# Storing the expert results from the sync engine's queue, three chunks behind the weights

**Profiler page.** How to read it: one execution, slowest core, us unless ns; L and a number is a source line. 1 busy time by engine, 2 the same in 40 slices (tenths; PEclk the granted TensorE clock), 3 DMA queues, 4 the chain that set the end, 5 groups by cost and what they waited for, 6 DMA issues and landing times. The chain is left out here.

```text
span 1987.8 us, 17890 instructions
## 1 busy us (share of the span) xinstructions
PE 1738.2 (87%) x7040; PEld 917.4 (46%) x7040; DVE 517.7 (26%) x1227; ACT 358.0 (18%) x768; POOL 19.2 (1%) x36
## 2 busy tenths in 40 slices
PE   6999859999999999579997888875999999999990
PEld 3444355444444444234446444435544444444440
DVE  2111161110111011233435899516110011101113
ACT  2000011111011111120002888401111111111111
POOL 0000000000000000100000000000000000000001
PEclk9999969999999999889996899996999999999995
DMA  5292108999999999351023000023799999999944
GB/s 169 64 358 97 46 1 325 403 406 399 396 408 393 402 404 396 126 162 62 21 64 127 1 1 1 1 92 134 303 404 409 397 394 415 388 407 401 396 188 145
DMA packets 115092, 482.36 MB, mean 243 GB/s; under 512 B 23472, under 2 KB 50096, under 8 KB 65072
## 3 DMA queue, kind: packets, MB, share of 16 engines
q1 hardware_dynamic: 102288, 455.55, 58.1%
q10 hardware_dynamic: 10400, 17.05, 2.4%
q0 software_dynamic: 2304, 8.39, 1.2%
HBM read 457.62 MB, written 23.33 MB: 242 GB/s over the span
## 5 line engine op out<-in xcount | busy, mean ns | idle before, releaser
L625 PE MATMUL ps<-raw,e_xT 128*64 128x512 f32 x2080 | 457.4, 592 | 1.4 <-ACT e_xT L665 1.4
L649 PE MATMUL ps<-raw,e_hT 128*64 128x512 f32 x1040 | 275.1, 678 | 33.6 <-DVE e_hT L702 33.6
L625 PEld LDWEIGHTS ps<-raw,e_xT 128*64 128x64 f32 x2080 | 148.6, 137 | 298.2 <-issue 296.4
L608 PE MATMUL ps<-e_pick,m_xhi 128*128 128x256 f32 x584 | 244.5, 419 | 22.2 <-DVE e_pick L689 22.2
L699 DVE TENSOR_TENSOR e_hid<-e_sg,ps 64x512 f32<-64x512 f32 x65 | 44.1, 679 | 742.3 <-ACT e_sg L672 742.3
L608 PE MATMUL ps<-e_pick,m_xlo 128*128 128x256 f32 x584 | 236.5, 405 | 0.0
L608 PEld LDWEIGHTS ps<-e_pick,m_xhi 128*128 128x128 f32 x584 | 196.4, 336 | 75.1 <-issue 52.7
L608 PEld LDWEIGHTS ps<-e_pick,m_xlo 128*128 128x128 f32 x584 | 197.5, 338 | 0.0
L342 PE MATMUL ps<-c_hT,raw 128*128 128x512 f32 x384 | 165.0, 592 | 2.3 <-DVE c_hT L228 2.3
L649 PEld LDWEIGHTS ps<-raw,e_hT 128*64 128x64 f32 x1040 | 77.7, 154 | 182.7 <-issue 140.2
L342 PEld LDWEIGHTS ps<-c_hT,raw 128*128 128x128 f32 x384 | 72.9, 190 | 93.8 <-issue 91.4
(11 more groups left out here) (234 smaller groups left out, 1300.1 us busy)
## 6 DMA issues: line engine op xcount, KB each, us to landing
raw<-in_expert_w_gate SPq DMA_DIRECT2D x130, 1024.0 KB, 8.4
raw<-in_expert_w_up SPq DMA_DIRECT2D x130, 1024.0 KB, 10.5
raw<-in_expert_w_down SPq DMA_DIRECT2D x130, 1024.0 KB, 7.9
slots_y<-e_ysb ACTq DMA_DIRECT2D x130, 128.0 KB, 6.9
raw<-in_conv_w_in SPq DMA_DIRECT2D x12, 1024.0 KB, 10.2
raw<-in_w_kv SPq DMA_DIRECT2D x6, 1024.0 KB, 6.8
c_wout<-in_conv_w_out SPq DMA_DIRECT2D x1, 4096.0 KB, 19.1
slots_y<-c_zero SPq DMA_DIRECT2D x8, 512.0 KB, 21.4
```

Of the source, the lines that this page charges most:

```text
L608: mm = pe.matmul(ps_x[n % 2][:, i * GS:(i + 1) * GS], x[:, t, 2 * kp + i::NK], pick[:, g % 2, t, :], start=(t == 0 and x is m.xhi), stop=( ...
L625: mm = pe.matmul(ps_gu[C - C * i:2 * C - C * i, :], xT[:, g % 2, k, u * C:(u + 1) * C], ring(m, slot)[:, kk * F:(kk + 1) * F], start=(k == ...
L649: mm = pe.matmul(ps_y[c % 2][n * C:(n + 1) * C, :], hT[:, 2 * h + kk, :], ring(m, slot)[:, kk * D + n * 512:kk * D + (n + 1) * 512], start ...
```

**Old kernel.**

| what | value |
|---|---|
| median of 3 runs | 2000.47 us (1997.76 to 2001.09) |
| profiled execution, its own time | 1989.83 us |
| its span | 1987.8 us |
| granted TensorE clock, mean | 0.928 of full speed |
| TensorE busy (matmul) | 1738.2 us, 87% |
| VectorE busy | 517.7 us, 26% |
| ScalarE busy | 358.0 us, 18% |
| share of 16 DMA engines, SyncE's queue (q1) | 58.1% for 455.55 MB |
| share of 16 DMA engines, ScalarE's queue (q10) | 2.4% for 17.05 MB |

**Reference program.**

```python
def hier_moe(h, w_rg, b_rg, w_re, b_re, w_gate, w_up, w_down):
    ...                                   # expert = the two experts of each token, weights = their shares
    xs = xf[row_tok].reshape(n_chunks, DISPATCH_ROWS, d)
    def run_chunk(args):
        xc, e = args
        return (jax.nn.silu(xc @ w_gate[e]) * (xc @ w_up[e])) @ w_down[e]
    ys = lax.map(run_chunk, (xs, chunk_exp)).reshape(n_rows, d)
    out = jax.ops.segment_sum(ys * row_w[:, None].astype(ys.dtype), row_tok, num_segments=n_tok)
```

**Patch.** The two store DMAs of a chunk leave ScalarE and are issued by SyncE, into the queue that carries the weights. For the fixed chunks from 3 on, SyncE issues the store of chunk c-3 between the second and the third weight piece of chunk c. After the pieces of chunk 31 it issues the stores of chunks 29, 30 and 31, and only then reads the overflow count. An overflow chunk's store comes right behind its own six pieces. Each store waits until its chunk has been evicted.

```diff
@@ act_step
             act.activation(ysb[:, c % 2, :], ps_y[c % 2][:], ACT.Copy).then_inc(s_yev, 1)
-            act.wait_ge(s_yev, c + 1)
-            for n in range(2):
-                act.dma_start(m.slots_y[c * C:(c + 1) * C, n * 512:(n + 1) * 512], ysb[n * C:(n + 1) * C, c % 2, :]
-                              ).then_inc(s_st[c % 2], 16)
@@ experts
+        def store_y(sp, c):
+
+            sp.wait_ge(s_yev, c + 1)
+            for n in range(2):
+                sp.dma_start(m.slots_y[c * C:(c + 1) * C, n * 512:(n + 1) * 512], ysb[n * C:(n + 1) * C, c % 2, :]
+                             ).then_inc(s_st[c % 2], 16)
+
@@ step of SyncE
                     for j in range(NPIECE):
                         sp.wait_ge(s_used, (c - 2) * NPIECE + j + 1)
                         load_piece(sp, m, L, c % 2 * NPIECE + j, e)
+                        if j == 1 and 3 <= c < E:
+                            store_y(sp, c - 3)
+                    if c >= E:
+                        store_y(sp, c)
+                if c == E - 1:
+                    for last in range(E - 3, E):
+                        store_y(sp, last)
```

**Predicted.** TensorE was taken to set the pace in the expert stages, with weights one chunk ahead. The sum was 12 us at the overflow chunk plus 2 us in layer 0, 14 us on 2000.5: 2014.5 us, range 2006 to 2023.

**Outcome.** New time over old: 1.0083, so slower.

With the change the kernel took 2013.83 us (median of 10 runs, 2006.59 to 2026.25), beside 1996.43 us of the kernel before on the same chip (10 runs, 1992.78 to 2001.09). The ratio is 1.0083, with a 95% interval of 1.0064 to 1.0103: about 16.6 us slower (12.8 to 20.6). The profiled execution took 2014.47 us, its span is 2012.7 us.

What follows compares the result with a forecast made beforehand.

Steps and rivals of the forecast that it cites:

- TensorE sets the pace of the stage, and the stores cost the same in either queue.: Expert stages: TensorE's chunk results come every 15.7 us, without waits for weights; stores are the same bytes in either queue.
- Taking the two issues a chunk off ScalarE is worth nothing.: ScalarE in the expert stages: it idles for most of each chunk, so two issues fewer gain nothing.
- The stores of the 32 fixed chunks wait for nothing: Fixed chunks: chunk c-3 is evicted before its store's turn, and its buffer is wanted a chunk later; no wait.
- The overflow chunk's pieces go out 3.7 us after the eviction of chunk 31 starts, and its gate and up products start 12 us late.: Layer 1's overflow chunk: pieces start about 1923, after the eviction at 1919.30; gate/up starts near 1931 instead of 1919.
- The second half of gate and up then waits again for weights, until some 5 us after the first starts.: Layer 1's overflow chunk: gate/up starts near 1931, and its second half waits again until 1936.
- The last eviction moves by 12 us.: Layer 1's overflow chunk: the last eviction moves from 1936.73 to about 1948, 12 us, all on the path.
- Layer 0's end grows by 2 us as SyncE reads the count after its last store.: End of layer 0's expert stage: SyncE loses its slack and reads the count after the last store; 2 us.
- Layer 1's end stays as it was.: End of layer 1's stage: TensorE's 20 us of leaving the overflow branches follow the last eviction, as before.
- The way to no loss: an idle spell lets the clock fall less often.: Idle before the overflow chunk: fewer clock dips, 1.7 us saved each; eight fewer bring 2001 us; same 0.08, faster 0.04.

**Why the prediction was right.**

The main cause of the measured 16.6 us (ratio 1.0083, 1.0064 to 1.0103) is one wait in program order. SyncE issues in order, and the change put the store of the last fixed chunk, 31, ahead of the weights of layer 1's overflow chunk. That store has to wait until chunk 31 is evicted, so the weights that used to be asked for a chunk early were not asked for until TensorE had nothing left to do. TensorE then waited 11.2 us for the first pieces, and its gate and up products took 1.6 us longer than in other chunks: 28.6 us between the last two evictions instead of 15.7 in an ordinary chunk at full clock. With that wait alone put into the kernel before, and no store moved, the time was 1.0058 of before (1.0031 to 1.0085), and 1.0073 (1.0044 to 1.0101) when the wait stood only in the overflow branch. With only the stores of chunks 0 to 28 moved it was 1.0007 (0.999 to 1.0024): no cost that the runs can tell from nothing.

The forecast was 14 us slower, 2014.5 us in a range of 2006 to 2023 us; measured were 16.6 us and 2013.83 us. That the two times lie only 0.7 us apart is partly luck: the forecast started from 2000.47 us, the median of three runs, while the ten runs beside the change gave 1996.43 us, and this difference hid that the cost itself was forecast some 2.6 us too small. Point by point:

- *TensorE sets the pace of the stage, and the stores cost the same in either queue.* Right. With only the stores of chunks 0 to 28 moved to the weights' queue, the time was 1.0007 of before and an ordinary gap between evictions 15.72 us, as before, although a store then took 8.7 us to land where it had taken 6.9. The Trainium skill, "DMA: Bandwidth & Descriptors", section "Issuing engines are not separate DMA queues", says that whichever engine issues them, DMAs run on the same 16 engines and interleave. This case's runs agree, in that ratio.
- *Taking the two issues a chunk off ScalarE is worth nothing.* Right: they took 1.1 us a chunk there, and the kernel that took those of chunks 0 to 28 away was no faster (1.0007).
- *The stores of the 32 fixed chunks wait for nothing.* Right for chunks 0 to 28 of each layer. The last ones do wait: with the overflow chunk's store, SyncE's queue had seven waits for an eviction, 81.6 us together. Only that of chunk 31 in layer 1, which holds back a load, shows as idle time of TensorE.
- *The overflow chunk's pieces go out 3.7 us after the eviction of chunk 31 starts, and its gate and up products start 12 us late.* Right: 3.5 us (1931.41 to 1934.90), and TensorE stood idle for 11.2 us.
- *The second half of gate and up then waits again for weights, until some 5 us after the first starts.* Right in what it took, though the wait itself did not show. The fourth piece landed 4.8 us after the first product (1947.4 and 1942.56). No second wait is recorded, because TensorE came out of its idle time at 0.54 of full clock for 3.5 us, near the 1.2 GHz level, and its first half lasted until just after that landing. The products took 8.6 us instead of 7.0; at full clock they would have waited for the piece and taken, by an estimate from the landing, some 8.4 us. With the wait alone put into the kernel before, the clock rose after fewer products, and there the second half was held up, by 0.3 us: the fourth piece landed at 1940.8, and the 17th product began at 1941.0. The Trainium skill's "TensorE: Matmul & The Clock Gate", section "Part 1: The HAM clock gate", tells of these two levels and says that activity releases the lower one. The trace agrees, with matmuls of up to 1112 ns after the idle time and 592 ns later.
- *The last eviction moves by 12 us.* Right: 28.6 us against the 17.4 of before is 11.2, and 12.9 against a chunk at full clock. The forecast's own two times, 1936.73 and 1948, lie 11.3 us apart and not 12. Before, the last chunk happened to be one with a stretch of lower clock, which the forecast did not take into account.
- *Layer 0's end grows by 2 us as SyncE reads the count after its last store.* Smaller: 6.7 instead of 5.3 us, with SyncE's wait for TensorE there down to 0.2 us. The end ran from the last eviction to the first gather of the combine. With SyncE only made to wait for chunk 31 before it read the count it took 5.5 us, and with the stores late but the count read first 5.7 us, so the 6.7 us came with both together. These are single executions.
- *Layer 1's end stays as it was.* It took 21.5 us and had taken 20.0; over the five other kernels, before included, it lay between 19.0 and 20.9 with the same code on TensorE, and SyncE still waited 13.7 us for TensorE there. What that 1.5 us is stays open.
- *The way to no loss: an idle spell lets the clock fall less often.* It did not happen: 23 gaps of about 17.4 us in the profiled execution before, 24 after.

The terms found in the trace, 12.9 in the overflow chunk and 1.35 at layer 0's end, make 14.3 us of the 16.6, inside the interval of 12.8 to 20.6. The kernel before had medians of 1999.91 and 1998.89 us in the later runs beside the experiments; the 1996.43 us beside the change is the lowest of the three. Not settled: with all stores in the weights' queue but the overflow pieces ahead of the last of them, the kernel was still at 1.0026 of before (1.0002 to 1.0049), and its trace shows no wait that would explain it.

**What to carry to other kernels.**

An engine that issues transfers in program order passes the wait of each on to all behind it: before a store is put into the queue that prefetches, look at the last iterations and at what follows the loop, where "some chunks behind" turns into "wait for the last one". Here the cost was not in the 58 store transfers a layer (chunks 0 to 28) that moved behind work long done, but in the store of chunk 31, placed ahead of the next prefetch. Where such a store must stay on that engine, issue the prefetches of what follows first, and the last stores after: in that order the gap was an ordinary 15.7 us again, and the kernel took 1.0026 of the time before (1.0002 to 1.0049).

**What the runs showed of the hardware that was not expected.**

The granted clock falls in a steady pattern: in every kernel, mostly two neighbouring chunks of each five take about 17.4 us instead of 15.7, though TensorE is busy for 484 of 500 us (1400 to 1900 us of the kernel before). TensorE's timeline of the kernel before shows a slow and an ordinary down product, each right after four small transposes and a wait of 0.52 us:

```profile
1866.87 5.26 PE L649 MATMUL ps<-raw,e_hT 128*64 128x512 f32 x16 [0.52 <-DVE e_hT L702]
...
1884.20 3.65 PE L649 MATMUL ps<-raw,e_hT 128*64 128x512 f32 x16 [0.52 <-DVE e_hT L702]
```

The 16 products take 5.26 or 3.65 us, at a granted clock of 0.69 and 1.00; single ones take up to 1116 ns, and 592 is the median. With 23 slow chunks in the execution, at 1.6 us each, that is 38 us, more than twice what the change cost. Since the wait of 0.52 us stands ahead of the slow and the ordinary product alike, it does not by itself tell why the clock falls in one and not in the other; no run here tested it.

The end of the stage with an overflow chunk is dear as well: 19.0 to 21.5 us from the last eviction of layer 1 to the first gather of the combine in all six kernels, against 5.3 to 6.7 us in layer 0. In layer 0 the whole block of overflow branches is passed over at once; in layer 1 it is entered, one body runs and fifteen are passed one by one. The gather is released by TensorE's sequencer in both, so that leaving the branches is the likely cause, but no run took them away.
